# Delta-rule scan: outputs of tiles 1 to 3 formed feature by token and turned back on TensorE

## What was changed

For tiles 1, 2 and 3 the operands of the output products are swapped: `u`, `v` and the state (64 columns) become the stationary operand, and the 128-column matrices over tokens the moving one. The result has two heads' features on the partitions and tokens along the free dimension, in one bank instead of two. `y_all` of such a tile holds this form after the first visit; after the second, two TensorE transposes bring the sum to PSUM token by feature, and ScalarE copies it back to `y_all`. The scan's next chunk waits for this copy before it writes that bank, and what reads the tile's outputs waits for the copy too. Tile 0 keeps its form. The step's estimate for the scheduler goes from 2870 to 1900 ns in those tiles, and a step of 330 ns is added.

```diff
+        turned_output = tile != 0
...
             pe.matmul(g.bank(0, 0, 256), low_t[0:HD, tile, :], up[d][0:HD, g.columns], start=True, stop=True)
+            if g.outputs:
+                pe.wait_ge(g.outputs_made, g.outputs)
             pe.matmul(g.bank(1, 0, 256), low_t[HD:P, tile, :], up[d][HD:P, g.columns], start=True,
...
+            if turned_output:
+                terms = [(lambda h: head(g.u, h), lambda h: g.g2_t[:, h, :]),
+                         (lambda h: head(v_g, h), lambda h: g.g3_t[:, h, :])]
+                if not first_of_scan:
+                    terms.insert(0, (g.before, lambda h: g.row(g.turned_ar, 1, h)))
+                for i in range(pairs):
+                    for n, (left, right) in enumerate(terms):
+                        for h in (2 * i, 2 * i + 1):
+                            last = pe.matmul(ps[h % 2 * HD:(h % 2 + 1) * HD, g.first_bank + 1, i * P:(i + 1) * P],
+                                             left(h), right(h), start=n == 0, stop=n == len(terms) - 1)
+            else:
...
-        yield dict(PE=2870)
-        y_g = y_all[:, tile, g.columns].rearrange("p (i b t) -> p i b t", i=pairs, b=2)
+        yield dict(PE=1900 if turned_output else 2870)
+        y_g, sums_of = y_all[:, tile, g.columns], g.bank(1, 0, 256)
+        if not turned_output:
+            y_g, sums_of = y_g.rearrange("p (i b t) -> p i b t", i=pairs, b=2), g.both(0, HD)
...
-                last = v.tensor_copy(y_g, g.both(0, HD))
+                last = v.tensor_copy(y_g, sums_of)
             else:
                 v.wait_ge(*other)
-                last = v.tensor_tensor(y_g, y_g, g.both(0, HD), ALU.add)
+                last = v.tensor_tensor(y_g, y_g, sums_of, ALU.add)
...
-        if other is not None:
+        if other is not None and not turned_output:
             y_ends[tile].append((ch.steps_done, ch.steps))
         yield dict(DVE=630)
+        if other is not None and turned_output:
+
+            @ch.block.tensor
+            def _(pe):
+                pe.wait_ge(ch.steps_done, ch.steps)
+                for i in range(pairs):
+                    last = pe.transpose(g.bank(1, 256 + i * P, P), y_g[:, i * P:(i + 1) * P], c.ident[:, :])
+                last.then_inc(g.outputs_turned, 1)
+
+            @ch.block.scalar
+            def _(s):
+                s.wait_ge(g.outputs_turned, g.outputs + 1)
+                s.activation(y_g, g.bank(1, 256, 256), ACT.Copy).then_inc(g.outputs_made, 1)
+            g.outputs += 1
+            y_ends[tile].append((g.outputs_made, g.outputs))
+            yield dict(PE=330)
```

More of the change, by code:

```diff
@@ L145, in __init__ @@
         self.root_tried = ctx.enter_context(nc.semaphore("root_tried"))
+        self.outputs_turned = [ctx.enter_context(nc.semaphore(f"scan_{n}_outputs_turned")) for n in range(4)]
+        self.outputs_made = [ctx.enter_context(nc.semaphore(f"scan_{n}_outputs_made")) for n in range(4)]
         self.skip_made = ctx.enter_context(nc.semaphore("skip_products_made"))
@@ L3902, in __init__ @@
             self.chain, self.pooled, self.pools = c.scans[n], c.pooled[n], 0
+            self.outputs_turned, self.outputs_made, self.outputs = c.outputs_turned[n], c.outputs_made[n], 0
             self.columns = slice(half_width * q, half_width * (q + 1))
@@ L4321, in _ @@
                             pe.matmul(out, head(left, h), head(right, h), start=left is g.beta, stop=left is g.kappa)
[L4322 to L4329, removed]
+            if turned_output:
[9 more added lines that the diff above has]
+            else:
+                for h in range(0 if first_of_scan else half_heads):
+                    pe.matmul(g.bank(h % 2, h // 2 * HD, HD), g.row(g.turned_ar, 1, h), g.before(h), start=h < 2,
+                              stop=False, skip_group_check=True)
+                for h in range(half_heads):
+                    out = g.bank(h % 2, h // 2 * HD, HD)
+                    pe.matmul(out, g.g2_t[:, h, :], head(g.u, h), start=first_of_scan and h < 2, stop=False,
+                              skip_group_check=True)
+                    last = pe.matmul(out, g.g3_t[:, h, :], head(v_g, h), start=False, stop=True, skip_group_check=True)
@@ L4415, in hybrid_mixer @@
             deal.join([scan(g, chain_ends([mixing] + attend)) for g in groups[2:4]] + [outputs()])
-    scan_ends = chain_ends(c.scans + [mixing] + attend)
+    scan_ends = chain_ends(c.scans + [mixing] + attend) + [(g.outputs_made, g.outputs) for g in groups]
     @c.block.tensor
```

## The program it belongs to

```python
def wkv_scan(r, decay, k, v, kk, b, s0, reverse):
    ...
    def step(s, inp):
        r_t, w_t, k_t, v_t, kk_t, b_t = inp
        sa = jnp.einsum('bhvk,bhk->bhv', s, -kk_t)
        s = s * w_t[:, :, None, :] + sa[..., None] * b_t[:, :, None, :] + v_t[..., None] * k_t[:, :, None, :]
        return s, jnp.einsum('bhvk,bhk->bhv', s, r_t)
    ...

def wkv_bidir(prep, s0s):
    ...
    return yf + yb, sf, sb
```

## Baseline

| | before |
|---|---|
| time, median of 3 runs | 3337.18 us (3323.59 to 3342.99) |
| time of the profiled execution | 3322.91 us |
| its span | 3320.8 us |
| TensorE matmul busy | 3105.4 us, 94% |
| TensorE weight load busy | 2681.8 us, 81% |
| VectorE busy | 2068.5 us, 62% |
| ScalarE busy | 1433.5 us, 43% |
| GpSimd busy | 266.2 us, 8% |

### One profiled run, no edit

One profiled execution on the slowest core, in us unless ns is written; L12 is line 12 of the kernel. 1 busy time (PEld: TensorE's weight loads), 2 busy tenths in 40 slices (PEclk: granted clock), 3 DMA queues, 4 the chain that ended last, 5 costly groups with the idle time before them and its releaser, 6 DMA issues.

```text
span 3320.8 us, 53782 instructions
## 1 busy us (share of the span) xinstructions
PE 3105.4 (94%) x22240; PEld 2681.8 (81%) x22240; DVE 2068.5 (62%) x2935; ACT 1433.5 (43%) x2031; POOL 266.2 (8%) x327
## 2 busy tenths in 40 slices
PE   8999999898999999989999788989999989898998
PEld 8987887897998788789777677867888868787796
DVE  5876645688786664566755676855333366577555
ACT  5455544445545545454544433324222344413444
POOL 2100000000100000000100122211000001034000
PEclk9999999999999999999999889989999989988999
DMA  9965545696985564579663000003333233501554
GB/s 264 283 187 168 164 150 177 206 277 204 269 264 168 156 175 146 170 213 276 207 191 115 2 9 3 3 22 96 96 94 99 67 93 91 146 1 32 150 179 140
DMA packets 457725, 477.58 MB, mean 144 GB/s; under 512 B 18592, under 2 KB 348512, under 8 KB 457504
## 3 DMA queue, kind: packets, MB, share of 16 engines
q1 hardware_dynamic: 435968, 398.71, 40.5%
q0 software_dynamic: 21536, 75.72, 6.8%
HBM read 473.32 MB, written 1.05 MB: 143 GB/s over the span
## 4 chain that ended last, share of the span: by engine, by line
PE 74%; DVE 15%; ACT 5%; issue 4%; DMA 1%; POOL 0%; DVEq 0%; ACTq 0%; SPq 0%; POOLq 0%
PE banks L364 20%; PE banks L366 20%; PE banks L365 20%; DVE weights_lo L350 2%; ACT weights_hi L342 1%; PE banks L5033 1%; DMA raw_weights<-in_hy_w_in 1%; PE banks L1429 1%; DVE arena L4679 1%; PE banks L4187 1%; DVE third_weights_split L350 1%; DVE arena L1590 1%; DVE first_input_split L1448 1%; PE banks L5004 1%; PE banks L4327 1%
## 5 line engine op out<-in xcount | busy, mean ns | idle before, releaser
L350 DVE TENSOR_TENSOR weights_lo<-raw_weights,weights_hi 128x1024 fp32r<-128x1024 f32 (+3 forms) x436 | 514.1, 1181 | 379.6 <-ACT weights_hi L342 345.9
L342 ACT ACTIVATE weights_hi<-raw_weights 128x1024 fp32r<-128x1024 f32 (+3 forms) x436 | 445.2, 1024 | 569.0 <-PE banks L366 540.7
L315 DVE TENSOR_TENSOR weights_lo<-raw_weights,weights_hi 128x1024 fp32r<-128x1024 f32 x152 | 187.8, 1236 | 352.0 <-ACT weights_hi L308 168.7
L364 PE MATMUL banks<-first_input_split,weights_hi 128*128 128x256 f32 (+1 forms) x1204 | 343.9, 286 | 10.7 <-DVE first_input_split L1448 4.5
L366 PE MATMUL banks<-first_input_split,weights_lo 128*128 128x256 f32 (+1 forms) x1204 | 341.7, 284 | 0.0
L365 PE MATMUL banks<-first_input_split,weights_hi 128*128 128x256 f32 (+1 forms) x1204 | 339.6, 282 | 0.0
L308 ACT ACTIVATE weights_hi<-raw_weights 128x1024 fp32r<-128x1024 f32 x152 | 161.3, 1061 | 404.1 <-PE banks L366 395.5
L350 DVE TENSOR_TENSOR third_weights_split<-raw_weights,third_weights_split 128x1024 fp32r<-128x1024 f32 (+1 forms) x192 | 229.8, 1197 | 150.8 <-ACT third_weights_split L342 129.1
L342 ACT ACTIVATE third_weights_split<-raw_weights 128x1024 fp32r<-128x1024 f32 (+1 forms) x192 | 198.7, 1035 | 237.1 <-PE banks L366 226.4
L364 PE MATMUL banks<-work_split,weights_hi 128*128 128x512 f32 (+2 forms) x792 | 275.3, 348 | 9.4 <-DVE input_split L2770 5.5
L365 PE MATMUL banks<-input_split,weights_hi 128*128 128x512 f32 (+2 forms) x792 | 273.2, 345 | 0.0
(11 more groups left out here) (666 smaller groups left out, 7135.8 us busy)
## 6 DMA issues: line engine op xcount, KB each, us to landing
raw_weights<-in_w_ffn_gu SPq DMA_DIRECT2D x176, 512.0 KB, 5.5
raw_weights<-in_w_in SPq DMA_DIRECT2D x144, 512.0 KB, 3.7
raw_weights<-in_mlp_w SPq DMA_DIRECT2D x128, 512.0 KB, 3.9
arena<-in_ada_w POOLq DMA_DIRECT2D x96, 512.0 KB, 5.6
raw_weights<-in_w_ffn_down SPq DMA_DIRECT2D x80, 512.0 KB, 4.3
raw_weights<-in_w_branch SPq DMA_DIRECT2D x48, 512.0 KB, 3.5
raw_weights<-in_hy_w_in SPq DMA_DIRECT2D x48, 512.0 KB, 4.2
raw_weights<-in_ssd_w_in SPq DMA_DIRECT2D x48, 512.0 KB, 3.9
```

The lines of the kernel that those rows point to most:

```text
L315: last = v.tensor_tensor(self.w_lo[:, u % 2, :], self.raw[:, u, :], self.w_hi[:, u % 2, :].bitcast(F32), ALU.subtract)
L342: last = s.activation(hi, raw, ACT.Copy)
L350: last = v.tensor_tensor(lo, raw, hi.bitcast(F32), ALU.subtract)
L364: pe.matmul(out, left_hi, right_hi, start=start, stop=False)
```

## On the chip

New time over old: 1.0061, so slower.

The changed kernel takes 3351.62 us (median of 20 runs, 3343.56 to 3365.93), the kernel before in the same rounds 3332.6 us (20 runs, 3323.55 to 3348.71). The ratio is 1.0061 with a 95% interval of 1.0047 to 1.0075: slower by 0.6%, about 20 us.

A forecast was written before the change was run, and what follows sets the result against it. TensorE was taken to set the pace in the four scans. About 8 us saved on the chain, less 1.5 us for transposes and 2 us for waits, gave about 4.5 us net: 3332 us, between 3319 and 3344.

The forecast's parts named there:

- the output work of sixteen chunks: In the four delta-rule scans: output steps take 36.4 us of TensorE, nearly nine tenths (about 32 us) on the chain.
- the new output step passes at 0.07 us per instruction: Output steps of twelve chunks, tiles 1 to 3: 1.65 or 1.1 us each, saving about 9 us, 8 on the chain.
- the transposes cost 1.5 us and the waits for the copy 2 us: After second visits to a tile: twelve transposes add 1.5 us; waits before next chunks add 0.5 us in four places.
- the net is about 4.5 us saved: Whole kernel: chain saving less transposes and waits leaves about 4.5 us, 0.13%; chance 0.85 of staying within 0.5%.
- the new order as the way to a slower kernel: In the scans: order and program-order waits costing over 2.5 us at six places give 3347 us; slower by over 0.5%: 0.06.

## Afterwards

### Why the prediction was wrong

The main cause of the measured outcome is the order of issue, not the products. The change gave the scheduler a shorter estimate of the output step (1900 for 2870 ns) and an extra step of 330 ns. In the traces the engines' order of work is that of before up to about 2020 us, where the two scans that join later begin their second chunks; from there on many steps of the four scans come in another order. With these estimates alone, on the old products, the kernel took 3367.8 us against 3330.1. With the whole change but the steps dealt in the order of before it took 3326.7 us against 3336.3, where the change as made took 3351.6 against 3332.6. In the new order TensorE was granted half its clock far more often: 0.88, 0.84 and 0.64 in three stretches of the scans, where it had been 1.00, 1.00 and 0.85, and 4420 instructions for 4408 kept it busy 35.1 us longer.

The clock carries the loss in the other executions too. Of the kernel before, 29 executions beside the experiments have their mean clock on record: at 0.967 they took 3323.5 to 3330.5 us, at 0.961 they took 3343.9 to 3350.6 us. The changed kernel never had more than 0.961, and at 0.961 it took 3343.6 to 3348.1 us. At an equal clock the two take about the same time; the new order makes the low clocks the usual ones.

- That the output work of sixteen chunks, 36.4 us, lies nearly nine tenths on the chain of waits compared unlike things: the stretch of 250 us that was read holds only 13 of the 16 output steps whole, about 31 us, and the chain's 32 us are practically all of that. This has no weight for the outcome.
- That the new output step passes at 0.07 us per instruction and so saves about 9 us was right in kind, a little high. The step with the state takes 1.91 us (1.65 forecast, 2.42 before), that without it 0.98 us (1.1 forecast, 1.83 before): 8 x 0.51 + 4 x 0.85 = 7.5 us. With the old order and nothing turned back the kernel gained 17 us (ratio 0.9947, 0.9925 to 0.9968). That is more than the products: in those rounds before ran at mean clocks from 0.959 to 0.967 and this kernel at 0.965 to 0.968. Among its runs at 0.967 (3318.57, 3319.62, 3318.85) and those of before at 0.967 (3323.53, 3326.49, 3325.28) the difference is 6.1 us, near the sum.
- That the transposes cost 1.5 us and the waits for the copy 2 us looks too low, and was of no weight for the outcome. With the order of before, the kernel took 3326.7 us with them and 3319.1 without, 7.6 us apart, a rough size (the intervals of the two ratios overlap); in the order of the change, leaving them out gave 3352.9 us, as slow as with them.
- That the net is about 4.5 us saved is the step that failed. The sum held the place of every other step fixed. The prediction named the new order as the way to a slower kernel, but gave it only the price of some waits in program order, six times 2.5 us, and a chance of 6%. The runs price the order at 3351.6 - 3326.7 = 25 us with the new products (medians of different rounds; by the ratios to before, 1.0061 and 0.9966, about 32 us) and at 37.7 us with the old ones. Most of it is TensorE's clock, for which the sum had no term: in the two traces its idle time grew by 6.6 us and its busy time by 35.1 us.

How the order does it can be read in part. The first products of the chunks of the two scans that join later, in the timeline of before:

```profile
2018.43 0.38 PE L3974 MATMUL banks<-arena 64*128 64x256 f32 x1
...
2025.61 0.48 PE L3974 MATMUL banks<-arena 64*128 64x256 f32 x1
...
2170.40 0.43 PE L3974 MATMUL banks<-arena 64*128 64x256 f32 x1
...
2179.32 0.48 PE L3974 MATMUL banks<-arena 64*128 64x256 f32 x1 [1.27 <-DVE arena L4362]
```

and of after, their second, one third and their fourth chunks, with transposes of the turn (L4382) between the first two:

```profile
2024.44 0.48 PE L3978 MATMUL banks<-arena 64*128 64x256 f32 x1
...
2025.69 0.44 PE L4382 MATMUL banks<-identity,arena 128*128 128x128 f32 x2
2026.06 0.70 PE L3978 MATMUL banks<-arena 64*128 64x256 f32 x2
...
2128.59 0.48 PE L3978 MATMUL banks<-arena 64*128 64x256 f32 x1 [3.36 <-DVE arena L4397]
...
2204.05 0.48 PE L3978 MATMUL banks<-arena 64*128 64x256 f32 x1 [0.55 <-DVE arena L4397]
...
2205.81 0.48 PE L3978 MATMUL banks<-arena 64*128 64x256 f32 x1 [0.69 <-DVE arena L4397]
```

Before, the second chunks of these two scans begin 7.2 us apart and the fourth ones 8.9 us apart. After, they begin 1.6 us and 1.8 us apart, though the third ones still 6.1 us (9.0 us before). With the new estimates alone on the old products the second and fourth chunks begin 1.3 us and 2.3 us apart; with the whole change in the order of before, 7.1 us and 9.6 us. So in the new order these two scans go nearly in step in part of their way, and both can wait for VectorE or ScalarE at once and then want TensorE at once. The waits of a chunk's first product for VectorE's state step are longer (total us, times, longest), before, after, and with the new estimates alone, 1995 to 2285 us:

```profile
PE banks L3974 <- DVE arena L4362: 2.0, 2, 1.3
PE banks L3978 <- DVE arena L4397: 6.8, 4, 3.4
PE banks L3974 <- DVE arena L4365: 6.6, 5, 2.2
```

These waits add 4.8 us after the change, against 6.6 us of added idle time in all. The clock is seen to fall behind the longest. Slices of 10 us of after (stretch; its length and the busy us, with instructions, of TensorE, weight loads, VectorE, ScalarE, GpSimd; then granted clock, DMA share, GB/s):

```profile
2000.00:2010.00 10.00, 10.00 (x62) 9.41 (x63) 3.08 (x9) 2.74 (x8) 0.00 (x0) 0.51 0.01 2
...
2030.00:2040.00 10.00, 7.26 (x166) 6.25 (x158) 9.90 (x23) 3.23 (x10) 2.43 (x3) 0.89 0.01 2
2040.00:2050.00 10.00, 9.19 (x202) 8.05 (x200) 6.58 (x15) 1.96 (x4) 1.97 (x3) 0.77 0.01 3
...
2120.00:2130.00 10.00, 6.64 (x103) 4.75 (x103) 7.08 (x20) 1.64 (x4) 1.34 (x2) 1.00 0.00 1
2130.00:2140.00 10.00, 9.19 (x145) 8.15 (x144) 7.01 (x17) 4.45 (x12) 2.41 (x3) 0.50 0.01 3
```

TensorE was idle for 3.36 us until 2128.59; its clock was 1.00 in 2120 to 2130 and 0.50 in 2130 to 2140, the lower of its two levels (1.2 GHz for 2.4), and after that slice, with TensorE busy for 9.19 of 10 us, it was 0.99 in 2140 to 2150. What the Trainium skill says in "TensorE: Matmul & The Clock Gate", Part 1, "The HAM clock gate", under "What's actually happening", agrees in kind: "the default state is throttled, and activity releases the throttle."

But the length of one idle time does not decide it here. In both kernels the same wait of TensorE for VectorE, before the transposes of one line (L4051 before, L4057 after), has one long case (total us, times, longest):

```profile
PE banks L4051 <- DVE arena L4042: 4.5, 4, 2.3
PE banks L4057 <- DVE arena L4048: 4.9, 3, 2.3
```

In before it lasts 2.33 us and ends at 2041.27, and the clock stays full, as it does in 2000 to 2010, where after has 0.51:

```profile
2000.00:2010.00 10.00, 10.00 (x139) 9.22 (x137) 4.84 (x13) 4.75 (x14) 0.00 (x0) 1.00 0.01 2
...
2030.00:2040.00 10.00, 6.70 (x166) 5.77 (x164) 9.86 (x19) 3.23 (x8) 4.36 (x6) 1.00 0.01 3
2040.00:2050.00 10.00, 7.61 (x264) 6.85 (x264) 8.86 (x17) 2.35 (x5) 4.14 (x6) 1.00 0.01 2
```

In after it lasts 2.32 us and ends at 2036.92, and the clock is 0.89 and 0.77 in the slices from 2030 to 2050. With the new products in the order of before it lasts 2.33 us and the clock falls too (0.83 in 2030 to 2040); with the whole change in the order of before it lasts 2.34 us and the clock stays at 1.00.

The fall of after near 2000 us lies ahead of its first transposes for the turn, at 2021.8 us, in a stretch where the order of the two kernels is still the same. The trace of the new estimates alone has one soon after 2000 us too (0.50 from 2010 to 2030), also ahead of its first change of order, and the traces of the five other experiments have none there. So the change of order does not explain every fall in a single trace, and some of it is likely chance; so the medians (about 20 us apart), not the two profiled executions (41.5 us), tell the size. What it is in the new order that takes the clock down, the two scans in step, the waits at the chunks' beginnings or something else, was not isolated and stays open; that the order does it was.

### What to carry to other kernels

When a scheduler fixes program order from estimated times, a new step or a better estimate is a change of the whole order behind it. Time such a change with the old order held (same estimates, new instructions in an existing turn) and the new order alone, or a good change is thrown away for a bad order: here the same instructions were 0.3% faster or 0.6% slower. Where the granted clock differs between executions of one kernel, as it does here (0.959 to 0.967 before), compare the clock by stretch, and the times at an equal clock, before any count of instructions.

### What had not been expected of the hardware

A TensorE that the records show busy for 84 to 90% of a stretch, with many small products, can still be granted half clock in much of it: 0.84 at 92.2 of 102.4 us busy after the change, 0.61 at 81.4 of 96.9 us with the new order alone. (Part of that busy time is the half clock itself: eight transposes pass in 1.02 us at full clock and took 1.90 us at half.) An idle time of 2.3 us at the same place of the program came with a fall of the clock in two traces and with none in two others. And added products did not bring it back: with four more products (eight instructions) in each of twelve output steps, 96 instructions in all, the mean clock was 0.951 to 0.959, against 0.953 to 0.961 without them.
